# Cross-attention softmax with each token's maximum, weights transposed on TensorE

## The edit

The scores of a head become [token, memory]: `pe_scores` uses 128 tokens of q as weights and streams the 256 memory columns of K, two blocks of tokens to a bank. VectorE takes each token's negated maximum (`dve_max`), ScalarE the exp of each block with that as bias and its sum accumulated, into a new tile P (`act_exp`), and VectorE multiplies P by the reciprocal of the sum (`dve_weights`). TensorE then transposes P by a matmul with an identity (`pe_probs`), ScalarE copies that to E, and the output matmuls read E as before; ScalarE copies their result to ba, with no multiplication. The sums by the ones matrix, their ln and exp, are gone. The numbers of steps stay, and all three step orders are new. Not shown: the new small tiles, P (where x_mean and x_t lie), and a cast of the identity to bf16 in the setup.

```diff
-SCHED = ("z y y z z y y z y f y y f y f z x f f f y y x x f x x f x f f x f x f x x y f f f f f y f x x x x f "
-         "f f f x f f y f f x f y x f y x f y f f f x f f y y f x y f x f y x y f y f y x f y f x f x x f x f "
-         "f y x x f y y x f x y y x y y y f f y f").split()
-FIRST = ("f f x f f f f f x f x x x f x f x f f x f x f x f f f f x x x x f x f f f f f f x x x f x x f f x x "
-         "f x f f f f f x f x f x x f f x f f x f x x f f f x f f f f f f").split()
-LAST = ("z y y z z y y z y y z x y y x y y y x x x y x x x y y x y x y y x x x x x x y x y x y x y x y x y x "
-         "x y x x y x x y x y x x x y x y y y y y").split()
+SCHED = ("z y y z z y y z y f y z y f y f f f x f f x y y x x x f y x f f x f x x f x y f f x f f f f x x f f "
+         "f x x f y x f x f f y x f y x f y x f f y x y f f f f f y x f y f f y f y y y f x y f f x f x f x f "
+         "y x f y f x x f x y y x x y y y f f y f").split()
+FIRST = ("f f f f f f x f x f x x x f x f x f f x f x f x f f f f f x x x x f f f f x f x f x x f x f x f f x "
+         "f f f x f x f f f x x f x x f x f f x f x x f f f x f f f f f f").split()
+LAST = ("z y y z z y y z y z x y y y x y y y x x x y x x x y y x x y y y x x x x x y x y x y x y x y x y y x "
+        "y x y x y x x x x y x x x x y x y y y y").split()
 
 
 class Arena:
...
     def pe_scores(n, hd):
+
         PE.wait_ge(S["q_ev"], 8 * n + 2 * hd + 2)
+        for i in range(2):
+            b = claim(BX, ("s", n, hd, i), "ex", 16 * n + 4 * hd + 2 * i + 2)
+            for tb in (2 * i, 2 * i + 1):
+                for kk in range(2):
+                    ins = PE.matmul(b[:, 256 * (tb % 2):256 * (tb % 2) + 256], bb[:, 2 * hd + kk, tb * 128:(tb + 1) * 128],
+                                    KT[:, 2 * hd + kk, :], start=kk == 0, stop=kk == 1)
+            ins.then_inc(S["sc"], 1)
+
+    def pe_probs(n, hd):
+
+        if n == 0 and hd == 0:
+            PE.wait_ge(S["ident_b"], 1)
+        PE.wait_ge(S["pn"], 16 * n + 4 * hd + 4)
         for mt in range(2):
-            b = claim(BX, ("s", n, hd, mt), "ex", 8 * n + 2 * hd + mt + 1)
-            for kk in range(2):
-                ins = PE.matmul(b[:], KT[:, 2 * hd + kk, mt * 128:(mt + 1) * 128], bb[:, 2 * hd + kk, :], start=kk == 0, stop=kk == 1)
-            ins.then_inc(S["sc"], 1)
+            b = claim(BX, ("t", n, hd, mt), "pt", 8 * n + 2 * hd + mt + 1)
+            for tb in range(4):
+                ins = PE.matmul(b[:, tb * 128:(tb + 1) * 128], P[hd % 2][:, tb, mt * 128:(mt + 1) * 128], ident_b[:],
+                                start=True, stop=True)
+            ins.then_inc(S["tr"], 1)
 
...
         for hd in range(4):
+            pe_probs(n, hd)
             if hd < 3:
                 pe_scores(n, hd + 1)
-            b = claim(BX, ("den", n, hd), "lden", 4 * n + hd + 1)
-            PE.wait_ge(S["ex"], 8 * n + 2 * hd + 2)
-            e = E[:, 2 * (hd % 2):2 * (hd % 2) + 2, :]
-            for mt in range(2):
-                ins = PE.matmul(b[:], ones_1[:], e[:, mt, :], start=mt == 0, stop=mt == 1)
-            ins.then_inc(S["den"], 1)
-            yield
+            yield
+            PE.wait_ge(S["pt"], 8 * n + 2 * hd + 2)
             for dt in range(2):
                 b = claim(BX, ("av", n, hd, dt), "attn", 8 * n + 2 * hd + dt + 1)
                 for mt in range(2):
-                    ins = PE.matmul(b[:], VV[:, mt, (2 * hd + dt) * 128:(2 * hd + dt + 1) * 128], e[:, mt, :],
+                    ins = PE.matmul(b[:], VV[:, mt, (2 * hd + dt) * 128:(2 * hd + dt + 1) * 128], E[:, 2 * (hd % 2) + mt, :],
                                     start=mt == 0, stop=mt == 1)
                 ins.then_inc(S["av"], 1)
             yield
...
+    def dve_max(n, hd):
+
+        for i in range(2):
+            DVE.wait_ge(S["sc"], 8 * n + 2 * hd + i + 1)
+            if 4 * n + hd >= 2:
+                DVE.wait_ge(S["ex"], 16 * n + 4 * hd - 4)
+            DVE.tensor_reduce(out=s_max[:, hd % 2, 2 * i:2 * i + 2], in_=BX["s", n, hd, i][:].rearrange("p (t m) -> p t m", t=2),
+                              axis=mybir.AxisListType.X, op=ALU.max, negate=True).then_inc(S["mx"], 1)
+
+    def dve_weights(n, hd):
+
+        DVE.wait_ge(S["ex"], 16 * n + 4 * hd + 4)
+        DVE.wait_ge(*dve_own.mark(DVE.reciprocal(out=s_rec[:, hd % 2, :], in_=s_sum[:, hd % 2, :])))
+        for tb in range(4):
+            DVE.tensor_scalar(out=P[hd % 2][:, tb, :], in0=P[hd % 2][:, tb, :], scalar1=s_rec[:, hd % 2, tb:tb + 1],
+                              scalar2=None, op0=ALU.mult).then_inc(S["pn"], 1)
+
...
-        for _ in range(5):
-            yield
-        DVE.wait_ge(S["q_mm"], 8 * n + 8)
+        for _ in range(4):
+            yield
+        dve_max(n, 0)
+        yield
         for hd in range(4):
-            yield
-            DVE.wait_ge(S["rden"], 4 * n + hd + 1)
-            for dt in range(2):
-                h = 8 * n + 2 * hd + dt
-                DVE.wait_ge(S["av"], h + 1)
-                DVE.tensor_tensor(out=ba[:, 2 * hd + dt, :], in0=BX["av", n, hd, dt][:], in1=x_t[:],
-                                  op=ALU.mult).then_inc(S["attn"], 1)
+            if hd == 0:
+                dve_weights(n, 0)
+            if hd < 3:
+                dve_max(n, hd + 1)
+            yield
+            if hd < 3:
+                dve_weights(n, hd + 1)
             yield
         yield from dve_residual(n, "o", "o_mm", "o_ev", "h1")
         yield
...
+    def act_exp(n, hd):
+        if hd >= 2:
+            ACT.wait_ge(S["tr"], 8 * n + 2 * hd - 2)
+        for tb in range(4):
+            ACT.wait_ge(S["mx"], 8 * n + 2 * hd + tb // 2 + 1)
+            ACT.activation(P[hd % 2][:, tb, :], BX["s", n, hd, tb // 2][:, 256 * (tb % 2):256 * (tb % 2) + 256], AF.Exp,
+                           bias=s_max[:, hd % 2, tb:tb + 1], accum_out=s_sum[:, hd % 2, tb:tb + 1]).then_inc(S["ex"], 1)
+
...
-        for hd in range(5):
-            if hd < 4:
+        act_exp(n, 0)
+        yield
+        for hd in range(4):
+            for mt in range(2):
+                u = 8 * n + 2 * hd + mt
+                ACT.wait_ge(S["tr"], u + 1)
                 if hd >= 2:
                     ACT.wait_ge(S["av"], 8 * n + 2 * hd - 2)
-                for mt in range(2):
-                    u = 8 * n + 2 * hd + mt
-                    ACT.wait_ge(S["sc"], u + 1)
-                    ACT.activation(E[:, 2 * (hd % 2) + mt, :], BX["s", n, hd, mt][:], AF.Exp).then_inc(S["ex"], 1)
-            if hd == 0:
-                yield
-                continue
-            h = 4 * n + hd - 1
-            ACT.wait_ge(S["den"], h + 1)
-            if hd > 1:
-                ACT.wait_ge(S["attn"], 2 * h)
-            ACT.activation(x_t[:], BX["den", n, hd - 1][:], AF.Ln).then_inc(S["lden"], 1)
-            ACT.wait_ge(S["lden"], h + 1)
-            ACT.activation(x_t[:], x_t[:], AF.Exp, scale=-1.0).then_inc(S["rden"], 1)
-            yield
+                ACT.activation(E[:, 2 * (hd % 2) + mt, :], BX["t", n, hd, mt][:], AF.Copy).then_inc(S["pt"], 1)
+            if hd < 3:
+                act_exp(n, hd + 1)
+            yield
+            for dt in range(2):
+                ACT.wait_ge(S["av"], 8 * n + 2 * hd + dt + 1)
+                ACT.activation(ba[:, 2 * hd + dt, :], BX["av", n, hd, dt][:], AF.Copy).then_inc(S["attn"], 1)
             yield
```

More of the change, by code:

```diff
@@ L145, in build_program @@
     ones_rms = ar.new("ones_rms", [128, 128], BF16)
-    ones_1 = ar.new("ones_1", [128, 128], BF16)
+    ident_b = ar.new("ident_b", [128, 128], BF16)
     wab = ar.new("wab", [128, 2, 4, 128], BF16)
@@ L152, in build_program @@
     Hl = ar.new("Hl", [128, 2, 16], F32)
+    s_max = ar.new("s_max", [128, 2, 4], F32)
+    s_sum = ar.new("s_sum", [128, 2, 4], F32)
+    s_rec = ar.new("s_rec", [128, 2, 4], F32)
     hlast = ar.new("hlast", [128, 4], F32)
@@ L181, in build_program @@
     E = ar.new("E", [128, 4, NT], BF16)
+    at_xm = ar.at
     x_mean = ar.new("x_mean", [128, NT], F32)
@@ L196, in build_program @@
     yxb = ar.new("yxb", [128, 4, NT], BF16)
+    ar.at = at_xm
+    P = [ar.new(f"P{i}", [128, 4, MEM], BF16) for i in range(2)]
     ar.at = at_ysq
@@ L653, in dve_program @@
         DVE.memset(ones_rms[:], 1.0 / 512.0)
-        DVE.memset(ones_1[:], 1.0).then_inc(S["ones"], 1)
+        DVE.engine_nop().then_inc(S["ones"], 1)
         DVE.memset(XL[:, :, 0:4], 0.0).then_inc(S["l_head"], 1)
@@ L789, in dve_program @@
         DVE.wait_ge(S["d_ident"], 16)
+        DVE.tensor_copy(ident_b[:], ident[:]).then_inc(S["ident_b"], 1)
         tt(T1[96:128], i4, d4, ALU.mult)
```

## The program it belongs to

```python
def memory_cross_attention(h, mem_n, w_q, w_k, w_v, w_o):
    ...
    scores = jnp.einsum('bshd,bmhd->bhsm', q.astype(jnp.float32), k.astype(jnp.float32))
    probs = jax.nn.softmax(scores * (CA_HEAD_DIM ** -0.5), axis=-1)
    out = jnp.einsum('bhsm,bmhd->bshd', probs, v.astype(jnp.float32))
    out = out.reshape(bsz, seq, D_MODEL).astype(h.dtype)
    return out @ w_o
```

## Baseline

| | before |
|---|---|
| device time, median of 3 runs | 2283.06 us (2279.29 to 2287.53) |
| the profiled execution's own time | 2281.53 us |
| its span, slowest core | 2280.4 us |
| PE busy | 1771.5 us, 78% |
| DVE busy | 1391.0 us, 61% |
| ACT busy | 1049.1 us, 46% |
| POOL busy | 424.2 us, 19% |
| spans of the cores | 2263.9 to 2280.4 us |
| mean granted TensorE clock of the cores | 0.896 to 0.902 |

### Profiler output for the unedited kernel

How to read it: one execution, slowest core, us unless ns; L and a number is a source line. 1 busy time by engine, 2 the same in 40 slices (tenths; PEclk the granted TensorE clock), 3 DMA queues, 4 the chain that set the end, 5 groups by cost and what they waited for, 6 DMA issues and landing times.

```text
span 2280.4 us, 29088 instructions; the slowest of 8 cores (2263.9 to 2280.4 us)
## 1 busy us (share of the span) xinstructions
PE 1771.5 (78%) x9228; PEld 821.5 (36%) x9228; DVE 1391.0 (61%) x2141; ACT 1049.1 (46%) x1494; POOL 424.2 (19%) x532
## 2 busy tenths in 40 slices
PE   0450124658499998999899989998999899999895
PEld 0250101223144443443344434443443344444342
DVE  3961524147757775777577757775876488644623
ACT  2220033245546654665465546564556465534412
POOL 1560020022312112201220122013101310120100
PEclk9755556778799999999999999999999999999998
DMA  6948973998265546544664476446634663443451
GB/s 127 218 114 185 245 167 98 215 248 259 76 241 192 175 151 226 209 154 161 214 225 140 166 248 213 147 156 225 225 136 159 220 232 130 148 166 138 135 189 55
DMA packets 89763, 406.34 MB, mean 178 GB/s; under 512 B 23568, under 2 KB 23824, under 8 KB 53136
## 3 DMA queue, kind: packets, MB, share of 16 engines
q1 hardware_dynamic: 76960, 364.89, 47.0%
q0 software_dynamic: 12656, 39.60, 10.3%
HBM read 358.25 MB, written 68.16 MB: 187 GB/s over the span
## 4 chain that ended last, share of the span: by engine, by line
PE 62%; DMA 17%; DVE 8%; ACT 5%; issue 4%; POOL 3%; SPq 1%; DVEq 0%; ACTq 0%; POOLq 0%
PE bank L412 35%; PE bank L607 17%; DMA outT<-R 3%; DMA R<-sc_z 3%; PE bank L351 2%; DMA F<-csl 2%; DVE R L823 2%; ACT R L1158 2%; DMA ring<-w_ff1b 1%; DMA ring<-sc_b 1%; PE bank L347 1%; PE bank L447 1%; PE bank L546 1%; PE bank L582 1%; DMA bf_ff1a<-ring 1%
## 5 line engine op out<-in xcount | busy, mean ns | idle before, releaser
L412 PE MATMUL bank<-h2b,ring 128*128 128x512 bf16 x2048 | 461.4, 383 | 30.7 <-ACT rl L1369 30.7
L607 PE MATMUL bank<-ffb,ring 128*128 128x512 bf16 x2048 | 452.2, 379 | 3.6 <-DVE ffb L1058 3.6
L1496 POOL TENSOR_SCALAR R<-R,vecs 128x512 f32<-128x512 f32 x192 | 203.8, 1073 | 947.2 <-ACT h2b L1158 493.9
L412 PEld LDWEIGHTS bank<-h2b,ring 128*128 128x128 bf16 x2048 | 200.8, 99 | 280.0 <-issue 48.3
L1058 DVE TENSOR_TENSOR ffb<-rl 128x512 bf16<-128x512 f32 x256 | 173.2, 691 | 197.3 <-ACT rl L1369 197.2
L607 PEld LDWEIGHTS bank<-ffb,ring 128*128 128x128 bf16 x2048 | 198.7, 98 | 240.0 <-issue 4.5
L1369 ACT ACTIVATE rl<-bank 128x512 f32<-128x512 f32 x256 | 148.0, 592 | 178.5 <-PE bank L412 167.6
L412 PE MATMUL bank<-ba,ring 128*128 128x512 bf16 x1024 | 228.7, 383 | 0.9 <-ACT bb L1331 0.9
L412 PE MATMUL bank<-hb,ring 128*128 128x512 bf16 x768 | 174.4, 386 | 27.6 <-ACT hb L1158 25.3
L1015 DVE SCALAR_TENSOR_TENSOR R<-R,bank 128x512 f32<-128x512 f32 x128 | 86.5, 684 | 134.9 <-POOL R L1496 89.5
L1309 ACT ACTIVATE bb<-R 128x1024 bf16<-128x1024 f32 x64 | 67.4, 1054 | 192.0 <-DVE R L1015 191.7
(11 more groups left out here) (223 smaller groups left out, 2688.6 us busy)
## 6 DMA issues: line engine op xcount, KB each, us to landing
ring<-bf_ff1a SPq DMA_DIRECT2D x32, 1024.0 KB, 4.9
ring<-bf_ff2a SPq DMA_DIRECT2D x32, 1024.0 KB, 7.1
ring<-bf_ff1b SPq DMA_DIRECT2D x32, 1024.0 KB, 6.6
ring<-bf_ff2b SPq DMA_DIRECT2D x32, 1024.0 KB, 4.9
ring<-sc_c SPq DMA_DIRECT2D x32, 896.0 KB, 6.7
ring<-bf_in SPq DMA_DIRECT2D x21, 1024.0 KB, 7.7
xt<-xT SPq DMA_DIRECT2D x8, 2048.0 KB, 9.0
sc_z<-xt SPq DMA_DIRECT2D x8, 2048.0 KB, 11.4
```

The source lines that it names most:

```text
L412: ins = PE.matmul(b[:], w[:, m % 4, kt, :], rhs(kt), start=kt == 0, stop=kt == 7)
L607: ins = PE.matmul(b[:], w[:, m % 2, kt, :], ffb[:, kt, :], start=kt == 0, stop=kt == 15)
L1496: POOL.tensor_scalar(out=r[:, kt, :], in0=r[:, kt, :], scalar1=vc(gname, kt), scalar2=vc(bname, kt), op0=ALU.mult, op1=ALU.add).then_inc(S ...
```

## Timing with the edit

The edit cost 1.2% of the run time.

The changed kernel takes 2311.41 us, the median of 4 runs (2308.83 to 2314.97), against 2283.64 us of 4 runs for the kernel before: a ratio of 1.0123 with an interval of 1.0100 to 1.0146, 28 us slower. The prediction was 2307 us.

A forecast was written before the change was run, and what follows sets the result against it. The prediction took TensorE as the limit in the middle of the run (busy 222.19 of 240 us), added 24 us of new attention waits (14 middle, 10 ends) to 2283 us and left the residual wait unchanged: 2307 us, range 2262 to 2350.

The forecast's parts named there:

- TensorE's own work: TensorE in attention: columns stay the same, matmuls rise from 10 to 20 per head, costing no more than 2 us.
- The other engines' work: Per head, ScalarE goes from 2.4 to 3.9 us, VectorE from 2 x 681 ns to about 2.3 us; both have room.
- The new waits: Longer chain from scores to output: 0.6 us on each of 24 middle heads (14 us), 1.2 on 8 end heads (10 us).
- The step orders: Output's DMA and reload's consumer both move earlier, so TensorE's 43.7 us wait for the first residual stays.
- other side: Earlier output DMA hides the reload, most of the 43.7 us go, new waits stay small: about 2262 us; faster 0.23.

## Afterwards

### Why the prediction was right, and for which of its reasons

The main cause: the new softmax puts VectorE twice into each head's chain from scores to output, once for the maximum and once to scale the weights by the reciprocal sum, and TensorE waits for it. With both taken out, and ScalarE's four exps and four copies and TensorE's transposes kept, the kernel took 2271.04 us, 0.9972 of the time before; with both in, 1.0123. The difference is 1.5% of the time before, or 34 us, more than the whole loss of 28 us. Whether TensorE waits for the hand-overs as such or for VectorE's own work in an in-order queue is not separated: both went out together. In the changed kernel TensorE idled 26.6 us before the transposes for VectorE's scaling, where it had idled 1.5 us around scores and sums.

**TensorE's own work.** The prediction said that columns stay equal and twice as many matmuls per head cost at most 2 us. A middle period bears this out. With the new softmax in the old step orders such a period held 210.35 us of busy TensorE, where it had been 210.00, though it lasted 12.7 us longer. A run of eight transposes took 0.61 to 1.01 us. The whole run does not: core 5 was busy 14.9 us longer after (1777.8 and 1792.7 us). With VectorE's two parts left out and all the small matmuls kept, core 3 was busy 1786.1 us against 1770.9 before, at the same mean granted clock of 0.899. So the pieces go with about 15 us more of busy time. They did not show in the time: that kernel took 0.9972 of the time before.

**The other engines' work.** It put ScalarE at 3.9 us per head instead of 2.4 and VectorE at 2.3 instead of 1.4. An exp of 256 columns with its sum started every 0.46 us, not 0.37 (the first at 541.75, the fourth at 543.12 us in the first head), a reduction took 685 ns, and the four scalings 0.87 us together. The Trainium skill, "VectorE: DVE Perf Modes", section "The perf-mode tier table", gives a tensor_reduce only the plain rate and a bf16 tensor_scalar in SBUF up to four times it. This trace agrees for the reduction, 685 ns for 512 elements out of PSUM, as long as the multiplication of 512 elements took in the kernel before (681 ns). The scaling of 256 elements took 282 ns, where VectorE's f32 operations with two inputs of 256 took about 430 ns: faster, but these short rows can't show a factor of four. ScalarE's part was not the bottleneck: with VectorE's parts left out ScalarE was busy 1082.3 us, as in the change (1083.0), and the loss was gone.

**The new waits.** It put 0.6 us on each of 24 heads in the middle and 1.2 us on each of 8 at the ends, 24 us. The waits for the scaled weights alone came to 14.3 us between 570 and 2000 us and to 12.3 us outside that stretch, close to the 14 and 10 us put there. Their form was another: not 0.6 us on each head but one wait of 2.2 to 2.8 us in each of six periods, ahead of the first head's transposes, and none ahead of the other three's. The last chunk has one such wait too, 2.9 us; only the first chunk's heads, 9.5 us in all, wait nearly every time. And these waits were not the whole price: 41 to 44 us lie between the old and the new softmax in the new orders, if the old one's fastest runs (2261.7 to 2265.1 us) are set against 1.0123 x 2277.98 = 2306.0 us, the change on the scale of that chip. So the term of 24 us for the new softmax was too small by 17 to 20 us. The remainder lies outside this one wait and was not traced one by one.

**The step orders.** Here the prediction's step failed. It said that the wait for the first residual would stay at 43.7 us, since the output's DMA and the reload's consumer both move earlier "with two y steps between as before". The wait fell to 20.8 us. That both move together was right: from the issue of the output's DMA to the projection's first matmul it took 8.85 us before (1085.20 to 1094.05) and 8.84 after (1104.62 to 1113.46). But that matmul is the wrong consumer. The mix projection works in groups of eight matmuls (a YS and a YLRU row below), each into one PSUM bank. It starts without the residual, as it has three banks, and only its fourth group must wait for VectorE to empty one. In the old order two y steps stood ahead of the projection and its first two x steps, of two groups each, stood together; the new order puts the two y steps between these x steps. TensorE on core 5 in one period of the kernel before:

```profile
1087.14 7.07 PE L607 MATMUL bank<-ffb,ring 128*128 128x512 bf16 x32
1094.05 1.03 PE L412 MATMUL bank<-YS,ring 128*128 128x512 bf16 x4
...
1098.36 1.03 PE L412 MATMUL bank<-YLRU,ring 128*128 128x512 bf16 x4
1107.01 1.86 PE L412 MATMUL bank<-YS,ring 128*128 128x512 bf16 x4 [7.62 <-DVE R L1015]
```

and after:

```profile
1116.92 7.07 PE L624 MATMUL bank<-ffb,ring 128*128 128x512 bf16 x32
1123.82 1.03 PE L418 MATMUL bank<-YS,ring 128*128 128x512 bf16 x4
1124.69 1.03 PE L418 MATMUL bank<-YLRU,ring 128*128 128x512 bf16 x4
1128.66 1.02 PE L418 MATMUL bank<-YS,ring 128*128 128x512 bf16 x4 [2.94 <-DVE R L1033]
```

The two y steps, 7.07 us together, now lie between the second and third group of the projection, where they fill the time ahead of the wait, and it falls from 7.62 to 2.94 us there. With the old softmax in the new orders the same wait was also halved, 39.5 to 20.9 us on core 5 in a stretch of four periods, so it is the order's doing. The new orders were worth 13 to 19 us by that kernel's undisturbed runs and cores, and the prediction had put this term at nothing. It is also the prediction's "other side": the gain that it named did come in good part, and was outweighed. ScalarE's table loads fell with the orders too, from 79 in a run to 65, and to 67 with the old softmax, so they are no part of the new softmax's price.

**Why the number was met.** By luck in its two terms: it added 24 us for the softmax and nothing for the orders, and the runs gave 41 to 44 us for the softmax and 13 to 19 us back from the orders. The two errors nearly cancel in 2307 against 2311 us.

**How much the refit mattered.** The prediction treated the orders as neutral. With the new softmax in the old orders the kernel took 2380.07 us, 4.45% or 102 us over before; with the refitted orders the loss is 1.23%, so they took off 3.2%, about 73 us, far more than the 13 to 19 us that they save with the old softmax. They were fitted to the new one. The new first and last orders had little to do with it: with those two put back the ratio was 1.0152, against 1.0123, intervals overlapping.

**Where it was paid.** Take the load of the next x as the mark of a period's end. Against the kernel before, one core's marks came 11.9 us later after the first period, 19.7 after the second, 17.8 after the sixth, and 29.4 at the end, so the four middle periods seem free. They were not. As means of the cores they took 901.9 us before and 903.0 after, but 883.7 with the old softmax in the same new orders and 880.4 with VectorE's two parts left out. The new softmax cost 19 to 23 us there, and the orders gave 18 back. At the ends the orders gave little and the loss stays visible. Most plainly so in the first chunk, where x has only f beside it and the chain is bare: from scores to the first output matmul about 9.1 us instead of 2.3 in the first head.

What stays open: whether the chain's hand-overs or VectorE's 33 us of added work are what TensorE waits for, the price of the maximum with the scaling kept (with the maximum alone taken out the interval was 1.0068 to 1.0186), and the 6 to 9 us between the kernel without VectorE's two parts (2271 us) and the fastest runs of the old softmax in the same orders.

### What to carry to other kernels

When engines run fixed interleaved programs, the busy time of an added step says little about its cost (33 us more of VectorE and 34 of ScalarE, neither of them full, against 41 to 44 us of time): count how often the stage's chain changes engine, and ask what other work stands between its steps. A part of the run that takes as long as before is not free if another change gives time back there; set it against a kernel that has only that other change. A refit of the order has to be judged together with the change, since the same softmax lost 102 us in one order and 28 in the other.

When you ask what a late input holds up, look for the instruction that truly waits on it (here the one that needs the fourth bank) and not for the first of the stage. Twice as many matmuls per head, of 256 and 128 columns instead of 512, made 0.35 us of difference to TensorE's busy time in a middle period and about 15 us in the whole run, which did not show in the time.

### What the runs showed of the hardware

In these traces a wait of TensorE can cost more than itself. In the rows of the mix projection before, the four matmuls after the 7.62 us wait took 1.86 us where such four had taken 1.03, and the next two fours 1.91 us each, the lower of the clock's two levels (1.2 and 2.4 GHz) by their pace; after the wait of 2.94 us in the changed kernel the same four took 1.02 us. With the old softmax in the new orders they took 1.87 us after a wait of 4.14 us, and the two rows behind 1.91 us each. In the same way the eight transposes took 1.01 us after a wait of 5.14 us and 0.61 us after one of 2.03 us. The length of the wait alone doesn't decide it: in the middle periods they took 1.01 us after a wait of 2.79 us and 0.61 us after one of 2.86 us. The granted clock of a middle period was 0.96 with the new softmax in the old orders and 0.97 before. This was seen in the traces; no run isolated it.

An exp with an accumulated sum is two entries in the trace, the activation of 472 ns and a read of the accumulator of 202 ns, but they overlap, and four of them follow each other every 0.46 us. A table load of ScalarE took 1.28 us and the exp began 1.29 us after its start (540.46 and 541.75 us).

The Trainium skill, "ScalarE: Activation LUTs", section "What ACT_TABLE_LOAD costs", gives 1283 ns for the load and a drain of about 1380 ns beside it. The trace agrees on the load and shows nothing of the drain, neither here nor in a busy queue before the change, where a load began at 1174.51 us, 0.02 us after the activation ahead of it ended, and the exp 1.30 us after the load's start.
